# A two-block network on one core: the retention decay's log computed beside the time steps' log, the retention inverse root as exp of a half log, and an eighth early expert unit in two separate buffers

### What is the reference?

```python
# first block, Mamba-2: time steps
dt = jax.nn.softplus(dt_pre.astype(f32) + dt_bias.astype(f32))

# second block: log of the retention decays, 2 directions x 4 heads
log_gf = jax.nn.log_sigmoid(ret_decay_logit[i, 0].astype(jnp.float32))
log_gb = jax.nn.log_sigmoid(ret_decay_logit[i, 1].astype(jnp.float32))

def _ret_out(y, g, norm_g):
    b, n, _, _ = y.shape
    mu = jnp.mean(y, axis=-1, keepdims=True)
    var = jnp.mean(jnp.square(y - mu), axis=-1, keepdims=True)
    yn = ((y - mu) * lax.rsqrt(var + GN_EPS)).reshape(b, n, RET_WIDTH) * norm_g.astype(jnp.float32)
    return (jax.nn.silu(g.astype(jnp.float32)) * yn).astype(g.dtype)

def _expert_choice_ffn(h, w_router, b_router, w_gate, w_up, w_down):
    b, n, d = h.shape
    cap = max(1, EC_CAPACITY_FACTOR * n // N_EXPERTS)
    logits = h.astype(jnp.float32) @ w_router.astype(jnp.float32) + b_router.astype(jnp.float32)
    aff = jax.nn.softmax(logits, axis=-1)
    gate, idx = lax.top_k(jnp.swapaxes(aff, 1, 2), cap)
    xs = jax.vmap(lambda hb, ib: hb[ib])(h, idx)
    a = jnp.einsum('becd,edf->becf', xs, w_gate)
    u = jnp.einsum('becd,edf->becf', xs, w_up)
    y = jnp.einsum('becf,efd->becd', jax.nn.silu(a) * u, w_down) * gate[..., None].astype(h.dtype)
    return jax.vmap(lambda yb, ib: jnp.zeros((n, d), yb.dtype).at[ib.reshape(-1)].add(yb.reshape(-1, d)))(y, idx)
```

### What was edited?

The log of the retention decays is begun in the function that computes the time steps' log: its magnitude, its Exp and its Ln stand beside those of the time steps. What follows the Ln (eight small operations of VectorE) stands in pass 12 of the feed-forward loop. In the retention norm, ScalarE computes exp(-0.5 * ln(var + eps)) in two activations, where it was a square root and VectorE's reciprocal. The first expert's unit 7 (the last of its up weights) is loaded ahead of the out projection, in two halves of 1 MB: one into uT, the other into the arena below the three extra units. For this the arena grows by 240 words in each partition and the residual stream by tokens (xtok) lies 416 words lower. The order of the ring's slots is shifted by one unit from there on.

```diff
@@ -43,7 +43,7 @@
 UNIT = 4096
 TB = 3
 
-WORDS = 22800
+WORDS = 23040
 
 
 TQ, TF_, TI, TG, TZ, TX, TBM, TCM = 0, 8, 16, 24, 32, 40, 48, 50
@@ -305,7 +305,7 @@
         xch = A.take(KT, L)
         mixg = A.take(D)
         junk = A.take(D)
-        xtok = Arena(dist_at).take(2, D)
+        xtok = Arena(FT * L + 4 * L).take(2, D)
         gtok = bc[:].rearrange("p a b -> p (a b)")
         at = CST["mask"][0] + 4 * L
         grow = (cst[:, at:at + 512], Arena(FF // P * L + 2 * L).take(512))
@@ -324,9 +324,10 @@
         Gt = A.take(L)
         xs = A.take(KT, CAP)
         ye = A.take(D)
-        EXTRA = 3
-        extra_at = WORDS - EXTRA * UNIT
-        assert A.at <= dist_at
+        EXTRA = 4
+        extra_at = WORDS - 3 * UNIT
+        assert A.at <= FT * L + 4 * L
+        assert FT * L + 4 * L + 2 * D <= extra_at - UNIT // 2
         xn = hT[:].rearrange("p a b -> p (a b)")[:, 0:2 * D].rearrange("p (w c) -> p w c", w=2)
 
 
@@ -345,6 +346,8 @@
         sum5, root5, inv5, sum6, root6, inv6 = (small[:, 240 + 2 * i:242 + 2 * i] for i in range(6))
         top, total, share = (small[:, 160 + 2 * i:162 + 2 * i] for i in range(3))
 
+
+        parted = [uT[:].rearrange("p a b -> p (a b)")[:, 0:UNIT // 2], arena[:, extra_at - UNIT // 2:extra_at]]
 
         def extra(i):
 
@@ -549,10 +552,15 @@
             def expert_unit(used, e, i, after=0, first=False):
 
 
-                dst = place(i, first)
+                dst = None if first and i == FIRST - 1 else place(i, first)
                 if i < 8:
                     w = a["w_gate_2" if i < 4 else "w_up_2"][0, after:][e]
                     src = w.rearrange("(b p k) c -> b p k c", p=P, k=2)[i % 4]
+                    if dst is None:
+                        sp.wait_ge(ev("units_used"), used)
+                        for k in range(2):
+                            sp.dma_start(parted[k], src[:, k, :]).then_inc(ev(f"extra{EXTRA - 1}_loaded"), 16)
+                        return
                     dst = dst.rearrange("p (k c) -> p k c", k=2)
                 else:
                     w = a["w_down_2"][0, after:].rearrange("e f c -> (e f) c")[bass.ds(e * DE, DE), :]
@@ -1154,7 +1162,7 @@
             def unit_loaded(e, i, first):
 
                 if first and len(EARLY) <= i < FIRST:
-                    pe.wait_ge(ev(f"extra{i - len(EARLY)}_loaded"), 16)
+                    pe.wait_ge(ev(f"extra{i - len(EARLY)}_loaded"), 32 if i == FIRST - 1 else 16)
                     return
                 s = unit_slot(i, first)
                 if first:
@@ -1174,11 +1182,13 @@
                 for half in range(2):
                     for i in range(4):
                         unit_loaded(e, 4 * half + i, first)
-                        w = place(4 * half + i, first).rearrange("p (k c) -> p k c", k=2)
+                        apart = first and 4 * half + i == FIRST - 1
+                        w = None if apart else place(4 * half + i, first).rearrange("p (k c) -> p k c", k=2)
                         for k in range(2):
+                            wk = parted[k] if apart else w[:, k, :]
                             for j in range(4):
                                 kt = 2 * i + k
-                                mm = pe.matmul(ps[32 * j:32 * j + 32, half, :], xs[:, kt, :], w[:, k, 512 * j:512 * j + 512],
+                                mm = pe.matmul(ps[32 * j:32 * j + 32, half, :], xs[:, kt, :], wk[:, 512 * j:512 * j + 512],
                                                start=kt == 0, stop=kt == KT - 1)
                         mm.then_inc(ev("units_used"), 1)
                 pe.wait_ge(ev("hidden"), e + 1)
@@ -1294,9 +1304,11 @@
                 act.wait_ge(ev("tiles_freed"), TN["dt"] + 1)
                 act.nop().then_inc(ev("dt_in"), 1)
                 act.wait_ge(ev("log_abs"), 1)
+                act.activation(small[:, 40:48], small[:, 32:40], ACT.Exp, scale=-1.0).then_inc(ev("log_exp"), 1)
                 act.activation(ch(6), ch(5), ACT.Exp, scale=-1.0).then_inc(ev("log_exp"), 1)
                 act.wait_ge(ev("log_one"), 1)
                 act.activation(ch(8), ch(7), ACT.Ln).then_inc(ev("log_log"), 1)
+                act.activation(small[:, 56:64], small[:, 48:56], ACT.Ln).then_inc(ev("log_log"), 1)
 
             def dt_end():
                 act.wait_ge(ev("m2_end"), 1)
@@ -1438,12 +1450,6 @@
 
             for n, (k, i) in enumerate(DOWN):
                 round_weights(f"d{k}.{i}")
-                if n == 4:
-                    act.wait_ge(ev("log_abs"), 2)
-                    act.activation(small[:, 40:48], small[:, 32:40], ACT.Exp, scale=-1.0).then_inc(ev("log_exp"), 1)
-                if n == 6:
-                    act.wait_ge(ev("log_one"), 2)
-                    act.activation(small[:, 56:64], small[:, 48:56], ACT.Ln).then_inc(ev("log_log"), 1)
                 if n >= 3 and DOWN[n - 3][1] == 2:
                     stream_squares(DOWN[n - 3][0])
             round_weights("q2")
@@ -1472,11 +1478,11 @@
 
             def ret_root(h):
                 act.wait_ge(ev("ret_mean"), 2 * h + 2)
+                act.activation(bc[:, 0, 0:L], ps[:, 3, 0:L], ACT.Ln, bias=eps[:, 0:1]).then_inc(ev("ret_mean_read"), 1)
+                act.wait_ge(ev("ret_mean_read"), 2 * h + 2)
                 if h:
                     act.wait_ge(ev("ret_normed"), h)
-                act.activation(bc[:, 0, 0:L], ps[:, 3, 0:L], ACT.Sqrt, bias=eps[:, 0:1]).then_inc(ev("ret_mean_read"), 1)
-                act.wait_ge(ev("ret_mean_read"), 2 * h + 2)
-                act.nop().then_inc(ev("ret_root"), 1)
+                act.activation(bc[:, 1, 0:L], bc[:, 0, 0:L], ACT.Exp, scale=-0.5).then_inc(ev("ret_root"), 1)
 
             for r in range(28):
                 n, m = divmod(r, 4)
@@ -1636,14 +1642,10 @@
                         st.link(ins)
                 ins.then_inc(ev("m2_conv_sum"), 1)
 
-            def log1p_of_exp(u, e, one, lg, tmp, turn):
-
-                st.link(stt(tmp, u, -1.0, u, ALU.mult, ALU.max))
-                dve.nop().then_inc(ev("log_abs"), 1)
-                dve.wait_ge(ev("log_exp"), turn)
-                st.link(ts(one, e, 1.0, None, ALU.add))
-                dve.nop().then_inc(ev("log_one"), 1)
-                dve.wait_ge(ev("log_log"), turn)
+            lgt = bcast8[:, 24:32]
+
+            def log1p_ends(e, one, lg, tmp):
+
                 st.link(tt(lg, lg, e, ALU.mult))
                 st.link(ts(tmp, one, -1.0, 1e-30, ALU.add, ALU.max))
                 st.link(dve.reciprocal(tmp, tmp))
@@ -1655,7 +1657,15 @@
             def dt_rows():
 
                 dve.wait_ge(ev("dt_in"), 1)
-                log1p_of_exp(ch(1), ch(6), ch(7), ch(8), ch(5), 1)
+                st(stt(small[:, 32:40], lgt, -1.0, lgt, ALU.mult, ALU.max))
+                st.link(stt(ch(5), ch(1), -1.0, ch(1), ALU.mult, ALU.max))
+                dve.nop().then_inc(ev("log_abs"), 1)
+                dve.wait_ge(ev("log_exp"), 2)
+                st(ts(small[:, 48:56], small[:, 40:48], 1.0, None, ALU.add))
+                st.link(ts(ch(7), ch(6), 1.0, None, ALU.add))
+                dve.nop().then_inc(ev("log_one"), 1)
+                dve.wait_ge(ev("log_log"), 1)
+                log1p_ends(ch(6), ch(7), ch(8), ch(5))
                 st.link(stt(ch(1), ch(1), 0.0, ch(8), ALU.max, ALU.add))
                 st.link(ts(ch(4), ch(1), chan[:, 0, 2:3], -1.0, ALU.mult, ALU.mult))
                 st.link(dve.tensor_tensor_scan(ch(0), cs("reset", 16)[:, 3 * T:4 * T], ch(4), 0.0, ALU.mult, ALU.add))
@@ -1938,6 +1948,10 @@
                     dve.tensor_copy(hx[:, 2 * c:2 * c + 2, L:2 * L], ps[:, 4 + c % 2, :].rearrange("p (k c) -> p k c", k=2)).then_inc(ev("ctx_copied"), 1)
                 if i == 15:
                     tt(gain5, mod[:, 16:24, 0], pc("postm", 0, 8), ALU.mult).then_inc(ev("tail_ready"), 1)
+                if i == 12:
+                    dve.wait_ge(ev("log_log"), 2)
+                    log1p_ends(small[:, 40:48], small[:, 48:56], small[:, 56:64], small[:, 32:40])
+                    st.link(stt(small[:, 80:88], lgt, 0.0, small[:, 56:64], ALU.min, ALU.subtract))
                 if i == 13:
                     tt(small[:, 216:224], pc("fin", 0, 8), pc("fin", 0, 8), ALU.mult).then_inc(ev("fin_squared"), 1)
                 if i == 18:
@@ -1956,10 +1970,6 @@
                 st.link(ts(rD[:, h % 2, 0:2, :], dist[:, 0:2, :], small[:, 80 + h:81 + h], None, ALU.mult))
                 st.link(stt(rD[:, h % 2, 0:2, :], dist[:, 2:4, :], small[:, 84 + h:85 + h], rD[:, h % 2, 0:2, :], ALU.mult, ALU.add))
                 dve.nop().then_inc(ev("ret_arg"), 1)
-
-            lgt = bcast8[:, 24:32]
-            log1p_of_exp(lgt, small[:, 40:48], small[:, 48:56], small[:, 56:64], small[:, 32:40], 2)
-            st.link(stt(small[:, 80:88], lgt, 0.0, small[:, 56:64], ALU.min, ALU.subtract))
 
             def context_rows():
                 dve.wait_ge(ev("ctx_root"), 1)
@@ -2051,9 +2061,8 @@
 
             def ret_norm(h):
```

(3 more changed lines are left out.)

### What does the profiler show before the change?

One profiled execution on the slowest core, in us unless ns is written; L12 is line 12 of the kernel. 1 busy time (PEld: TensorE's weight loads), 2 busy tenths in 40 slices (PEclk: granted clock), 3 DMA queues, 4 the chain that ended last, 5 costly groups with the idle time before them and its releaser, 6 DMA issues.

```text
span 1729.1 us, 20537 instructions
## 1 busy us (share of the span) xinstructions
PE 1374.9 (80%) x8373; PEld 834.2 (48%) x8373; DVE 481.6 (28%) x901; ACT 409.9 (24%) x622; POOL 231.6 (13%) x100
## 2 busy tenths in 40 slices
PE   6999999999998999897776666667666666675665
PEld 4777788879998888854221222122212221221221
DVE  3443567626457365733000000000000000000001
ACT  3242356526664443612000000000000000000001
POOL 0000000027876754400000000000000000000000
PEclk9999999999999999996877887887888888888887
DMA  7843522139443563254999999999999999999995
GB/s 243 329 180 134 195 98 97 50 133 327 153 156 142 199 223 118 99 243 184 428 428 430 428 427 430 427 428 430 427 429 430 426 429 430 426 429 430 426 429 249
DMA packets 92189, 523.98 MB, mean 303 GB/s; under 512 B 7993, under 2 KB 30929, under 8 KB 64353
## 3 DMA queue, kind: packets, MB, share of 16 engines
q1 hardware_dynamic: 91913, 523.08, 74.4%
q10 hardware_dynamic: 216, 0.06, 0.0%
HBM read 522.08 MB, written 1.05 MB: 303 GB/s over the span
## 4 chain that ended last, share of the span: by engine, by line
DMA 46%; PE 44%; DVE 7%; ACT 2%; issue 1%; POOL 0%; SPq 0%; DVEq 0%; ACTq 0%
DMA ring<-in_w_up 23%; DMA ring<-in_w_down 23%; PE ps L842 9%; PE ps L634 5%; PE ps L638 5%; PE ps L635 5%; PE ps L1181 3%; PE ps L860 3%; PE ps L1194 3%; PE ps L1093 2%; PE ps L621 1%; PE ps L683 1%; PE ps L779 1%; DVE arena L1768 1%; DMA arena<-in_x 0%
## 5 line engine op out<-in xcount | busy, mean ns | idle before, releaser
L1181 PE MATMUL ps<-ring,arena 128*32 128x512 f32 x2000 | 299.2, 743 | 164.2 <-DMA ring<-in_w_up 138.5
L1559 POOL TENSOR_TENSOR ring_r<-ring,ring_r 128x1024 fp32r<-128x1024 f32 (+1 forms) x96 | 231.4, 2426 | 501.7 <-ACT ring_r L1233 500.9
L1194 PE MATMUL ps<-ring,arena 128*32 128x512 f32 x1024 | 175.2, 820 | 104.3 <-DMA ring<-in_w_down 97.5
L1181 PEld LDWEIGHTS ps<-ring,arena 128*32 128x32 f32 x2000 | 65.1, 126 | 381.5 <-DMA ring<-in_w_up 209.6
L634 PE MATMUL ps<-arena_r,ring_r 128*128 128x258 f32 (+2 forms) x752 | 226.9, 302 | 10.0 <-PE ps L638 3.0
L638 PE MATMUL ps<-arena_r,ring_r 128*128 128x258 f32 (+2 forms) x752 | 220.2, 293 | 0.0
L842 PE MATMUL ps<-uT,ring 128*128 128x272 f32 x832 | 203.7, 402 | 3.2 <-DVE uT L1603 3.2
L842 PEld LDWEIGHTS ps<-uT,ring 128*128 128x128 f32 x832 | 159.0, 194 | 38.8 <-issue 7.1
L634 PEld LDWEIGHTS ps<-arena_r,ring_r 128*128 128x128 f32 x752 | 143.0, 190 | 17.0 <-issue 9.3
L638 PEld LDWEIGHTS ps<-arena_r,ring_r 128*128 128x128 f32 x752 | 142.8, 190 | 2.8
L1194 PEld LDWEIGHTS ps<-ring,arena 128*32 128x32 f32 x1024 | 33.2, 131 | 227.7 <-DMA ring<-in_w_down 149.1
(11 more groups left out here) (365 smaller groups left out, 1436.2 us busy)
## 6 DMA issues: line engine op xcount, KB each, us to landing
ring<-in_w_gate SPq DMA_DIRECT2D x64, 2048.0 KB, 25.9
ring<-in_w_down SPq DMA_DIRECT2D x64, 2048.0 KB, 26.3
ring<-in_w_up SPq DMA_DIRECT2D x61, 2048.0 KB, 22.2
ring<-in_w_in SPq DMA_DIRECT2D x20, 2048.0 KB, 11.6
ring<-in_w_ada SPq DMA_DIRECT2D x12, 2048.0 KB, 8.0
ring<-in_ffn_w_up SPq DMA_DIRECT2D x22, 1024.0 KB, 8.0
ring<-in_w_out SPq DMA_DIRECT2D x6, 2048.0 KB, 9.2
ring<-in_ffn_w_down SPq DMA_DIRECT2D x4, 2048.0 KB, 8.7
```

Of the source, the lines that this page charges most:

```text
L1181: mm = pe.matmul(ps[32 * j:32 * j + 32, half, :], xs[:, kt, :], w[:, k, 512 * j:512 * j + 512], start=kt == 0, stop=kt == KT - 1)
L1194: mm = pe.matmul(ps[32 * j:32 * j + 32, half, :], heT[:, j, 32 * i:32 * i + 32], w[:, j, 512 * half:512 * half + 512], start=i == 0, stop= ...
L1559: pool.tensor_tensor(r_(w), w, f_(rounded(c)), ALU.subtract).then_inc(ev("w_lo"), 1)
```

### How fast was the old version?

| what | us |
|---|---|
| median of 3 runs | 1725.61 (1721.76 to 1726.12) |
| the profiled execution: its time, its span | 1730.88, 1729.1 |
| PE busy, of the span | 1374.9 (80%) |
| DVE, ACT, POOL busy | 481.6, 409.9, 231.6 |
| chain that ended last | DMA 46%, PE 44%, DVE 7%, ACT 2%, issue 1% |
| DVE, decay's log with what it waited for in it | 531.3 to 544.5 |
| DVE, context rows behind it | 544.5 to 552.9 |
| ScalarE, one table load | 1.28 |
| DMA rate, 900 to 1700 us | 428 GB/s |

### What did the forecast say?

Bounds: TensorE with its feeding engines up to the first expert, then the saturated DMA stream of expert weights. 5.0 - 0.8 + 1.0 + 4.9 = 10.1 us less, 1715.5 us; range 1710.5 to 1720.5 us.

### Did it help?

Run time stayed within half a per cent, down by 0.39%.

| what | before | after |
|---|---|---|
| median of the runs, us | 1725.36 (1721.76 to 1726.12) | 1717.83 (1714.83 to 1720.96) |
| the profiled execution's span, us | 1729.1 | 1716.0 |

The ratio is 0.9961, 95% interval 0.9949 to 0.9972: 7.5 us less (4.8 to 8.8). That is 0.4% less, and the near end of the interval lies at 0.28%. The spans of the two profiled executions differ by 13.1 us, which is more than the change gives: before's profiled execution was a long one (1730.88 us against a median of 1725.36).

What follows compares the result with a forecast made beforehand.

Steps and rivals of the forecast that it cites:

- the log: Decay's log off VectorE ahead of the first feed-forward output tile: 5.0 of 5.9 us of TensorE waits back, less 0.8.
- the inverse root: Retention norm: a reciprocal of 1.76 us leaves the chain, Ln's table load delays out products about 0.8; net gain 1.0 us.
- the early unit: Eighth 2.1 MB unit fills the first DMA gap, so one less streams after expert 0 begins: 4.9 us at 429 GB/s.
- The fear that the shifted ring order or the half units would slow the stream: Expert stream at 424 instead of 429 GB/s over 915 us: 11 us cost, time 1726.5 us; chance of slower 0.02.
- The charge of 0.8 us: Cost of the log's eight small operations in a feed-forward pass where VectorE idles about 3.3 us, and time-step additions.
- The reciprocal of 1.76 us: One reciprocal on the chain in the retention norm, claimed to go; the others are off the chain.
- the load of Ln's table: Retention norm, ahead of the first out products: a table load of 1.28 us, claimed to delay them about 0.8 us.

### Why was the prediction right in its range and wrong in one step?

The prediction was 10.1 us less, in three parts: 4.2 for the log, 1.0 for the inverse root and 4.9 for the early unit. The chip showed 7.5 us less (ratio 0.9961, 0.9949 to 0.9972), 1717.83 us, within the range of 1710.5 to 1720.5. It came out 2.6 us short of the forecast, since the log gave 3.4 us too little and the inverse root more than was forecast.

The main cause of the gain, by the traces, is the early unit. The DMA stream behind the first expert's start is saturated to the end (428 GB/s from 900 to 1700 us in the kernel before) and sets it. With an eighth unit loaded in the gap ahead of the out projection's release, this stream lasts 894.8 and 894.9 us in two profiles of the changed kernel, 894.7 in each of two variants of it, 895.3 with the unit added alone, and 899.5 to 899.8 in three profiles with seven units. That is 4.8 us less for the changed kernel, where 2.1 MB at 429 GB/s had given 4.9. The timed runs are less clear: the unit alone gave 2.7 us (0.5 to 4.1), and adding it to the kernel with the new log and root gave 4.5 (7.5 against 3.0). The fear that the shifted ring order or the half units would slow the stream did not come true.

The step that failed is the log. The prediction held that VectorE would be some 13 us earlier without it, and that 5.0 of the 5.9 us for which TensorE waited there, on VectorE's tile and on GpSimd's rounded weights, would come back. VectorE did begin the context rows 13.3 us earlier. But their eight scaling operations, each with two operands in SBUF, took 14.8 us in place of 4.2: they had lain in a pause of GpSimd, and now they lay beside its subtractions. TensorE's waits fell only to 3.3 us. Of the 5.9 us, 1.2 was not there in two other profiles with the old log (4.7 us each), so 1.4 to 2.6 us came back and not 5.0. With the price of the moved operations the whole stretch from the out projection's first tile to the last feed-forward tile fell only by 0.8 us (244.3 to 243.5, means of three profiles each), where the forecast was 4.2.

Two variants of the changed kernel show why. With the inverse root of the context rows held in PSUM, so that each operation read one operand from SBUF, the eight took 3.2 us beside unbroken subtractions, the waits for VectorE and GpSimd vanished and the stretch was 238.6 us. With the context rows moved behind the fourth tile, they were slow again (12.5 us), yet these waits fell to 1.2 us and the stretch was 3.4 us shorter. In both, an estimated 1.7 us of the shortening is TensorE's clock, which fell to 0.50 in this stretch in the changed kernel and not in these two. So both links are shown in the traces: GpSimd's work stretches these operations, and the tile behind them on VectorE's queue holds TensorE. What the end of the kernel gains from it is not: the first of the two took 1715.41 us, with an interval that overlaps the changed kernel's, and the second 1718.10 beside 1718.24 us.

The Trainium skill says in SBUF — State Buffer, Who interferes with whom, that a VectorE instruction with two SBUF inputs contends with a GpSimd instruction that reads SBUF, and that the later one is blocked for the other's whole length. The trace agrees: 14.8 us with two such inputs, 3.2 with one.

The charge of 0.8 us, for the log's eight small operations inside the feed-forward loop and the additions at the time steps, was right for the loop; a cost of the additions is not shown, since the profiles differ by 2.5 us ahead of the out projection whether the log is there or not. The lead of the changed kernel's timeline over the old one fell from 0.9 to 0.15 us between the pass ahead of them and the loop's end. They took 6.0 us (469.0 to 475.0), two of them 2.3 to 2.4 us each and the others 0.2, and the idle time of the loop absorbed most of it.

The inverse root was forecast at 1.0 us, and its stretch became 1.9 us shorter on average (181.1 to 179.2). The reciprocal of 1.76 us left the chain, and the load of Ln's table put 0.87 us onto it (the gap ahead of the out products grew from 0.61 to 1.48 us), both as forecast. Of VectorE's operations on that chain, one fell from 2.48 to 0.49 us and another grew from 0.41 to 1.99, since they met GpSimd's at other moments, 0.4 us less in all. That gain was no part of the forecast and came by luck. The three make 1.3 us in sum, and so much the stretch shrank in the two profiles in which TensorE's clock fell once in it as in the kernel before (181.1 to 179.7 and 179.8). In the third, where the granted clock stayed at 1.00 there, the first 48 out products took 20.84 us in place of 22.54, and the stretch 178.2. The Trainium skill, ScalarE: Activation LUTs, section Table sets: the hidden batching unit, has one load for ln followed by exp, as one set holds both. The trace shows two loads of 1.28 us here, so the measurement decides, and it bears out the cost that was forecast.

Parts and whole: with the early unit alone the kernel was timed 2.7 us faster (ratio 0.9986, 0.9976 to 0.9997), with log and root alone 3.0 us (0.9988, 0.9975 to 1.0002), with both together 7.5. From the out projection's first tile to the last landing the profiles do add up: 4.9 and 3.3 us for the parts, 8.2 for the whole. Behind it stands a tail of 14.6 to 18.2 us, whose length in one and the same kernel differed by 3.6 us with TensorE's granted clock, and ahead of it a front of 350.9 to 353.4 us in these six profiles. Whether these alone make the parts' times fall short of the whole's is open, as the timed executions have no such marks. So it is also open why the early unit alone gave less time (at most 4.1 us by its interval) than its stream was shortened by.

### What carries over to other kernels?

An operation taken off a queue moves all that follows it to another time, so ask what runs beside the followers there. A VectorE operation with two SBUF operands that was cheap in GpSimd's pause can cost three times as much beside it, and one operand in PSUM takes this away. Where a saturated DMA stream sets the end, bytes moved into an idle gap ahead of it shorten it at its own rate (4.8 us for 2.1 MB here), though the timed gain of that part alone was 2.7 us. To judge changes of half a per cent, compare stretches between marks over several profiles: one pair of spans differed by 13.1 us here where the medians differ by 7.5.

### What did the runs show of the hardware that was not expected?

- VectorE's three-operand multiply of 128x256 took 0.48 us at best and up to 2.6 us beside GpSimd's subtractions (median 2.07 of eight); with one source in PSUM it took 0.48 us beside the same subtractions. The answers for this line, of the changed kernel and of the one with the source in PSUM (duration in ns, least, median and most; first and last start):

```profile
L1978 DVE SCALAR_TENSOR_TENSOR arena<-arena,small,bc x8: 476/2066/2619, 533.0 to 545.2; 128x256 f32<-128x256 f32 x8
```

```profile
L1978 DVE SCALAR_TENSOR_TENSOR arena<-ps,small,arena x8: 476/478/484, 530.2 to 532.9; 128x256 f32<-128x256 f32 x8
```

- Operations of 128x8 suffered as much: 2.37 and 2.31 us for the first two of the log's end, 0.17 us for later ones of the same form, one with one input in SBUF among them. The first two lay beside two of GpSimd's subtractions (468.70 to 473.71 us), the later ones in the pause behind them. VectorE's timeline of the changed kernel:

```profile
469.03 2.37 DVE L1649 TENSOR_TENSOR small<-small 128x8 f32<-128x8 f32 x1
471.43 2.31 DVE L1650 TENSOR_SCALAR small<-small 128x8 f32<-128x8 f32 x1
...
474.01 0.17 DVE L1652 TENSOR_TENSOR small<-small 128x8 f32<-128x8 f32 x1
474.21 0.17 DVE L1653 TENSOR_SCALAR small<-small 128x8 f32<-128x8 f32 x1
```

- The granted clock in the last products was 0.50 in one execution and 1.00 in another of the same kernel, for 3.5 of the 3.6 us by which their tails differ.
